# Values and ones side by side as one 128-column stationary in the mLSTM's sums

## The edit

The stationary tile of a key block becomes 128 columns: for the first head of a pair the values lie in columns 0 to 63 and ones in 64 to 127, for the second head the other way round. One product per key block then gives numerator and denominator in the two halves of a bank, and each head of the pair has a bank of its own. The ones are written once a layer; the copy of the values, the absolute value and the last multiplication become two instructions of half the size each (half the columns or half the partitions).

```diff
+    def by_block(self, t):
+        return t.rearrange("p (b d) -> p b d", b=NB)
 ...
-        s_bank, row_bank, num_bank, den_bank = [self.bank[b] for b in (4, 5, 6, 7)]
+        s_bank, row_bank, *sum_banks = [self.bank[b] for b in (4, 5, 6, 7)]
 ...  pe_mlstm
-            vt = sp(8 + i)
+            vt = sp(8), sp(9)
 ...
                         pe.wait_ge(a, a["tokens", l, i])
+                        pe.wait_ge(v, v["ones", l])
 ...
-                        self.mm(num_bank[part, b * P:b * P + P], vt[:, j * P + e * HD:j * P + e * HD + HD], src, first, final)
-                        last = self.mm(den_bank[part, b * P:b * P + P], self.ones[:, 0:HD], src, first, final)
+                        last = self.mm(sum_banks[e][:, b * P:b * P + P], vt[e][:, j * P:j * P + P], src, first, final)
 ...  dve_mlstm
+        v.e.memset(self.by_block(sp(8))[:, :, HD:P], 1.0)
+        v.e.memset(self.by_block(sp(9))[:, :, 0:HD], 1.0).then_inc(done.tick("ones", l), 1)
 ...
-            v.e.tensor_tensor(self.u[:, MV + i, :], num_bank[:], den, ALU.mult).then_inc(done.tick("out", l, i), 1)
+            for e in range(2):
+                part = slice(e * HD, e * HD + HD)
+                last = v.e.tensor_tensor(self.u[part, MV + i, :], sum_banks[e][part, :], den[part], ALU.mult)
+            last.then_inc(done.tick("out", l, i), 1)
 ...  act_mlstm
-            a.e.activation(sp(8 + i), row_bank[:], ACT.Copy).then_inc(done.tick("tokens", l, i), 1)
+            if i:
+                a.wait_ge(pe, pe["sums", l, 1, NB - 1])
+            for e in range(2):
+                part = slice(e * HD, e * HD + HD)
+                last = a.e.activation(self.by_block(sp(8 + e))[:, :, part], self.by_block(row_bank[:])[:, :, part], ACT.Copy)
+            last.then_inc(done.tick("tokens", l, i), 1)
 ...
-            a.e.activation(den, den_bank[:], ACT.Abs).then_inc(done.tick("den", l, i), 1)
+            for e in range(2):
+                part, other = slice(e * HD, e * HD + HD), slice(HD - e * HD, P - e * HD)
+                last = a.e.activation(den[part], sum_banks[e][other, :], ACT.Abs)
+            last.then_inc(done.tick("den", l, i), 1)
```

More of the change, by code:

```diff
@@ L1027, in pe_mlstm @@
             for e in range(2):
-                h, part, wt = 2 * i + e, slice(e * HD, e * HD + HD), weights[e]
+                h, wt = 2 * i + e, weights[e]
                 ahead = weigh(h + 1) if h < 3 else iter(())
```

## What the kernel has to compute

```python
S = jnp.einsum('bhtd,bhsd->bhts', qb, kb) * jnp.exp(D - m_t[..., None])
num = jnp.einsum('bhts,bhsv->bhtv', S, vb) + ...      # weighted sum of values
den = jnp.sum(S, axis=-1) + ...                       # sum of the weights alone
h = num / jnp.maximum(jnp.abs(den), jnp.exp(-m_t))[..., None]
```

## Baseline

| what | value |
| --- | --- |
| median of three runs | 3933.51 us |
| the profiled execution's own time | 3931.43 us |
| its span | 3930.1 us |
| PE matmul busy | 3568.4 us, 91% of the span |
| VectorE, ScalarE, GpSimd busy | 1358.0, 1130.7, 1278.8 us |
| share of the chain that ended last | PE 82%, VectorE 13%, ScalarE 3%, issue 1% |
| granted PE clock over the span | 0.925 of full speed |

### Its profile

The page is one execution under the profiler, slowest core; times in us unless marked ns, Lnnn a source line. Parts: engine busy times, 40 slices in busy tenths (PEclk is TensorE's granted clock), DMA queues, the critical chain, the costliest instruction groups (busy, mean ns, idle before and its releaser), DMA issues.

```text
span 3930.1 us, 37316 instructions
## 1 busy us (share of the span) xinstructions
PE 3568.4 (91%) x15666; PEld 2807.9 (71%) x15666; DVE 1358.0 (35%) x2169; ACT 1130.7 (29%) x1545; POOL 1278.8 (33%) x335
## 2 busy tenths in 40 slices
PE   6887899998967999999996799989999889969998
PEld 5654588886734788888875688868888666647887
DVE  4337541323166422221228521242212332463123
ACT  2234332322144322322222322222222222223222
POOL 4210044442200344444433444444444420014442
PEclk9987799999977999999998899999999987769999
DMA  3110023332200233333331233324333220012332
GB/s 114 60 50 1 22 91 103 93 90 65 65 18 1 75 97 97 97 89 94 102 91 54 65 95 99 91 91 145 102 97 93 79 89 27 1 38 77 95 101 71
DMA packets 462184, 296.78 MB, mean 76 GB/s; under 512 B 14330, under 2 KB 454192, under 8 KB 462016
## 3 DMA queue, kind: packets, MB, share of 16 engines
q1 hardware_dynamic: 453664, 277.09, 24.3%
q10 hardware_dynamic: 8352, 17.30, 1.3%
HBM read 285.97 MB, written 8.39 MB: 75 GB/s over the span
## 4 chain that ended last, share of the span: by engine, by line
PE 82%; DVE 13%; ACT 3%; issue 1%; POOL 0%; DMA 0%; SPq 0%; ACTq 0%; DVEq 0%
PE bank L472 23%; PE bank L473 23%; PE bank L474 23%; PE bank L313 12%; DVE ta L733 1%; DVE xl L745 1%; DVE x L735 1%; DVE ta L1107 1%; DVE ta L512 1%; PE bank L1858 0%; POOL wlo L412 0%; DVE u L1391 0%; DVE scr L1632 0%; DVE ta L1888 0%; DVE tiny L1380 0%
## 5 line engine op out<-in xcount | busy, mean ns | idle before, releaser
L412 POOL TENSOR_TENSOR wlo<-raw,whi 128x2048 fp32r<-128x2048 f32 (+3 forms) x288 | 1210.3, 4203 | 2514.2 <-ACT whi L405 2514.2
L472 PE MATMUL bank<-xh,whi 128*128 128x512 f32 x2432 | 976.2, 401 | 70.1 <-DVE xl L745 54.4
L473 PE MATMUL bank<-xl,whi 128*128 128x512 f32 x2432 | 960.7, 395 | 0.0
L474 PE MATMUL bank<-xh,wlo 128*128 128x512 f32 x2432 | 960.4, 395 | 0.0
L405 ACT ACTIVATE whi<-raw 128x2048 fp32r<-128x2048 f32 (+3 forms) x288 | 503.4, 1748 | 712.3 <-PE bank L474 677.3
L472 PEld LDWEIGHTS bank<-xh,whi 128*128 128x128 f32 x2432 | 465.6, 191 | 198.7 <-DVE xl L745 49.3
L474 PEld LDWEIGHTS bank<-xh,wlo 128*128 128x128 f32 x2432 | 464.8, 191 | 99.6
L473 PEld LDWEIGHTS bank<-xl,whi 128*128 128x128 f32 x2432 | 465.7, 191 | 93.0
L472 PE MATMUL bank<-ah,whi 128*128 128x512 f32 x1216 | 473.0, 389 | 0.0
L473 PE MATMUL bank<-al,whi 128*128 128x512 f32 x1216 | 473.0, 389 | 0.0
L474 PE MATMUL bank<-ah,wlo 128*128 128x512 f32 x1216 | 473.0, 389 | 0.0
(11 more groups left out here) (333 smaller groups left out, 3331.6 us busy)
## 6 DMA issues: line engine op xcount, KB each, us to landing
raw<-in_ffn_w_gate SPq DMA_DIRECT2D x88, 512.0 KB, 4.0
raw<-in_ffn_w_up SPq DMA_DIRECT2D x88, 512.0 KB, 5.2
raw<-in_w_up SPq DMA_DIRECT2D x64, 512.0 KB, 4.8
raw<-in_w_down SPq DMA_DIRECT2D x64, 512.0 KB, 4.9
raw<-in_w_in SPq DMA_DIRECT2D x56, 512.0 KB, 4.7
raw<-in_ffn_w_down SPq DMA_DIRECT2D x64, 384.0 KB, 3.9
raw<-in_ffn_w_down SPq DMA_DIRECT2D x64, 320.0 KB, 3.5
raw<-in_w_out SPq DMA_DIRECT2D x16, 512.0 KB, 4.0
```

The source lines that it names most:

```text
L412: g.e.tensor_tensor(self.wlo[slot][:, 0:n], self.raw[slot][:, 0:n], self.whi[slot][:, 0:n].bitcast(F32), ALU.subtract).then_inc(self.lo_ma ...
L472: pe.e.matmul(bank, hi[:, at:at + P], xh, start=k == ks[0], stop=False)
L473: pe.e.matmul(bank, hi[:, at:at + P], xl, start=False, stop=False)
L474: last = pe.e.matmul(bank, lo[:, at:at + P], xh, start=False, stop=k == ks[-1])
```

## Timing with the edit

Change in run time: -0.38%.

| | before | after |
| --- | --- | --- |
| median of seven runs, us | 3936.27 (3931.60 to 3938.17) | 3921.41 (3916.20 to 3922.42) |
| the profiled execution's own time, us | 3931.43 | 3917.50 |
| its span, us | 3930.1 | 3916.2 |
| PE matmul busy, us; instructions | 3568.4; 15666 | 3544.2; 15506 |

The ratio is 0.9962, 95% interval 0.9950 to 0.9973: 14.9 us less by the medians, 10.6 to 19.7 us by the interval.

The account below looks back on a forecast made before the run. PE was taken to bound the kernel where the change acts. From 3933.5 us, less 17.6 for the products with ones, plus 2.4 for the split tails, gave 3918.3; predicted 3918.5 us, range 3910 to 3927.

Parts of the forecast that it names:

- The main cause: On PE's path in both layers' mLSTM: removing 160 recorded instructions with ones, 0.11 us each, saves 17.6 us.
- So I expect no rise: Remaining mLSTM products on PE: 128 stationary columns instead of 64 cost no more, still 0.11 us per instruction.
- The rival, an unhidden full load: Remaining products: full float32 load unhidden, 0.08 us more each, 12.8 us given back, total 3935 us; no separate chance given.
- the reading from the score products: Score products already have 128 stationary columns; their six loads start 0.11 us apart, so wider tiles should cost no more.
- The tails: Absolute value and last product after each layer's second pair, split by partitions: 1.2 us more per layer, 2.4 in all.
- The slack of the copies: Split copy of values in the mLSTM: slack of several us, so no cost.
- of the ones: Writing of ones, once a layer: slack of several us, so no cost.
- Nothing else should take over: Rest of the kernel: dense order fixed, GpSimd and DMA far from busy there, so no new bound; no cost added.

## Afterwards

### Why the prediction was right, with terms missing

**The main cause: right.** The prediction was that the 80 products with ones (160 recorded instructions, two for each float32 product) cost 0.22 us each, all on PE's path, 17.6 us. With those products alone left out, and nothing else of the change, the kernel took 3918.14 us against 3934.96, 16.8 us less. The mLSTM stretch of a layer, from the first copy of the values to the exponential of the second pair's row, was 8.56 us shorter in the first layer and 8.75 us in the second, 17.3 us together. That there are 80 products fewer is the main cause of the measured gain of 14.9 us (16.7 us when both kernels were measured again). That a row of 273 ns stands for 0.11 us was the reading that mattered: at face value the products would have promised 160 x 0.273 = 43.7 us.

**The step that failed: "So I expect no rise" as the whole effect of shape.** The prediction asked only whether 128 stationary columns would be dearer, and put the answer at zero. They are cheaper in this place. With the new product of 128 columns issued twice for each key block, so with as many instructions as before, the mLSTM stretches were 2.09 and 2.25 us shorter than before: 4.3 us that the sum lacked. (The first layer's stretch varied by up to 1.5 us between two traces of one kernel, the second's by 0.14 us, so the second layer carries this reading.) The trace shows the pauses in the weight loads, 0.35 us ahead of the 64-column tiles and 0.17 us behind them, where they meet the dense 128x128 products, and none where the sums are 128 wide. The Trainium skill, "TensorEngine Tiling (Array Packing)", section Key Properties, says that changing the tiling mode, and not just the tile, drains the engine; the trace agrees so far that the pauses stand where the shape of the tile changes and go when it no longer does. That the engine drains in them no run shows. No run changed the shape of the scores or of the dense products, so the price of each single change of shape was not measured by itself. Over its four steps (one for each block of queries) a head gained about 0.5 us beyond the count.

**The rival, an unhidden full load: wrong.** It had each remaining instruction pay the 0.19 us of a load alone. Eight loads of the full tile started 0.13 us apart and sixteen 0.12 us apart, and on the chain eight such instructions took 0.89 us and sixteen 1.78 us, 0.11 us each. So the reading from the score products, which fill only 64 rows, was good for 128 rows too.

**The tails: right, a little small.** The absolute value and the last product of a pair were split by partitions; expected were 1.2 us more per layer, since such halves do not get shorter. The stretch from the row's exponential to the first squares went from 5.95 to 7.39 us, 1.44 us per layer and 2.9 us in all, against 2.4. In the kernel before with these two operations split and nothing else, that stretch was 7.25 us, 1.30 us more. The other 0.14 us is a later start: the absolute value begins 0.62 us behind the row's exponential instead of 0.49, and why is not shown. Splitting the tails alone made the kernel slower, by a ratio of 1.0015 (1.0005 to 1.0024); undoing the split in the kernel after made it 4.1 us faster by the medians.

**The slack of the copies: right; of the ones: wrong, though it hardly cost anything.** The split copies of the values cost PE nothing: it is busy for the whole of the mLSTM stretch, as before. The writes of ones were given slack of several us and had none. They lie on the chain that ended last, behind VectorE's evacuation of the gates' bank and ahead of its first operation that reads the gates. The chain in the second layer of the kernel after:

```profile
908.93 0.27 DVE spare L1078
909.20 0.27 DVE spare L1079
```

From the start of that evacuation to that operation it took 7.06 us in the second layer and 8.85 us in the first, in each of the four traces with the ones; without them it took 6.74 and 8.99 us. The 0.54 us of writing was in part made up by the four small copies behind it, which took 4.74 and 4.27 us together instead of 4.97 and 4.96; why they did is not shown. Net it is 0.3 us more in one layer and 0.1 us less in the other.

**"Nothing else should take over": off by 2 us in the traces.** The mixers behind the second layer's mLSTM, from the first squares to the next dense weights, took 198.24 and 198.47 us in two traces of after, 196.31 and 196.29 us in two of before. Behind the first layer's they took 196.41 and 197.28 us after, 196.55 and 196.84 us before. The granted clock changes within them; of each two rows below (stretch, length; PE, PEld, DVE, ACT, POOL busy with counts; granted clock, DMA share, GB/s), the first lies at half clock (1.2 GHz) and the second at full (2.4 GHz). Second layer before:

```profile
1094.00:1117.00 23.00, 12.93 (x50) 6.19 (x50) 12.25 (x24) 12.18 (x17) 0.00 (x0) 0.50 0.08 28
1118.00:1130.00 12.00, 8.03 (x56) 3.62 (x56) 6.17 (x15) 5.92 (x9) 0.00 (x0) 1.00 0.00 0
```

After:

```profile
1075.00:1102.00 27.00, 16.18 (x55) 7.18 (x56) 12.94 (x26) 13.32 (x18) 0.00 (x0) 0.50 0.08 25
1103.00:1112.00 9.00, 6.06 (x44) 2.80 (x44) 4.69 (x11) 4.42 (x7) 0.00 (x0) 1.00 0.00 0
```

In windows of 1 us this half clock lasts from 1093.4 to 1117.3 us before (23.9 us) and from 1074.8 to 1102.1 us after (27.3 us); counted from the first squares (1086.88 and 1069.04 us) the clock is back at full 30.4 us later before and 33.1 us later after. Over the whole stretch the mean granted clock was not lower after (0.74 against 0.73), so if the clock is the cause, it is by where in the stretch it is low, and not by how much of it. In the eight traces, two layers each, the mixers took 195.5 us where this first half clock lasted 20.5 us (one stretch), 196.3 to 197.5 us where it lasted 23.9 us (twelve), and 197.7 to 198.5 us where it lasted 27.3 us (three). That fits the clock as the cause, but no run held it fixed. Nor can the 2 us be put down to one part of the change: in the second layer the mixers took 197.73 us with the tails alone split, 197.52 us with only the products with ones left out, 197.20 us with the wide product issued twice, and 197.21 us in the kernel after with its tails whole.

**The sum.** From the terms as measured: 17.3 us for the count, 4.3 us for the shape, less 2.9 us for the tails and 2 us for the mixers behind the second layer, is 16.7 us. The medians differ by 14.9 and 16.7 us, with intervals of 10.6 to 19.7 and 11.8 to 21.7 us; the prediction had 15.2 us. Its mechanism was right in the count and the tails, but that the number came so close is in part luck: it left out 4.3 us on one side and 2.5 us on the other (2 us of mixers and 0.5 us of tails), and the remaining difference is within the spread of the runs.

### What to carry to other kernels

Price a small product by the distance between starts in a timeline, and not by its row's duration; here the two are 0.11 and 0.273 us. When a narrow stationary tile stands between full ones, count the changes of shape as well as the products, and ask of a wider tile whether it saves them. Here an operation split by partitions cost its whole length twice (1.20 us in two halves against 0.59), so look whether its end lies on the chain before splitting it.

### What the runs showed of the hardware that was not expected

- A change between the 128x128 tiles of the dense products and 128x64 tiles cost, over entry and exit together, about (1.20 - 0.88) = 0.3 us in the last step of a head; widening the tiles to 128 columns took it away, at the same number of instructions. The steps that begin with 64-row score tiles kept that pause ahead of them (0.35 us) and gained less: about 0.15 us in the second and third step of a head, nothing in the first, which is followed by other products with four rows.
- The moments of the first fall and rise of the granted clock in these thinly used mixers, counted from the first squares, were the same to 0.2 us in two runs of one kernel in the second layer, but in the first layer they lay 0.3 us apart in two runs of before and 1.6 us apart in two of after. So a stretch behind an edit can take another time though its code is unchanged: the same mixers took anything from 195.5 to 198.5 us in sixteen stretches, which is as much as several of the effects measured here.
